# Issuing the two halves of the chunk-state products alternately, head by head, in a hybrid conv + HGRN2 + MoE layer

## What was changed

`state_sums` issues head 0 of chunk 0, head 0 of chunk 1, head 1 of chunk 0 and so on, where it issued four heads of chunk 0 and then four of chunk 1; the state part of `outputs` does the same. The products, their operands and their places are the same. Each of the two last MATMULs of a step raises the semaphore, so that `o_ready` now counts two for each tile. `next_state` now waits for both counts of `dstate_ready` before its first update of a tile, where it waited for one.

```diff
-                for s, out in ((0, pD), (1, pT)):
-                    rows = slice(s * CH, (s + 1) * CH)
-                    for h in range(NH):
-                        last = nc.tensor.matmul(out[:, h * P:(h + 1) * P], scr[rows, (i % 2) * 512 + h * P:(i % 2) * 512 + (h + 1) * P],
-                                                v[rows, i, h * P:(h + 1) * P], start=True, stop=True)
-                    last.then_inc(dstate_ready, 1)
+                for h in range(NH):
+                    at = (i % 2) * 512 + h * P
+                    upper = nc.tensor.matmul(pD[:, h * P:(h + 1) * P], scr[0:CH, at:at + P], v[0:CH, i, h * P:(h + 1) * P],
+                                             start=True, stop=True)
+                    lower = nc.tensor.matmul(pT[:, h * P:(h + 1) * P], scr[CH:P, at:at + P], v[CH:P, i, h * P:(h + 1) * P],
+                                             start=True, stop=True)
+                upper.then_inc(dstate_ready, 1)
+                lower.then_inc(dstate_ready, 1)
...
-                for s in range(2):
-                    at = i * P + s * CH
-                    for h in range(NH):
-                        last = nc.tensor.matmul(pO[s * CH:(s + 1) * CH, cols_of(h)], qd[:, h, at:at + CH],
-                                                c.state[:, s, cols_of(h)], start=False, stop=(s == 1 and h == NH - 1),
-                                                skip_group_check=True)
-                last.then_inc(o_ready, 1)
+                at = i * P
+                for h in range(NH):
+                    left = nc.tensor.matmul(pO[0:CH, cols_of(h)], qd[:, h, at:at + CH], c.state[:, 0, cols_of(h)],
+                                            start=False, stop=h == NH - 1, skip_group_check=True)
+                    right = nc.tensor.matmul(pO[CH:P, cols_of(h)], qd[:, h, at + CH:at + P], c.state[:, 1, cols_of(h)],
+                                             start=False, stop=h == NH - 1, skip_group_check=True)
+                left.then_inc(o_ready, 1)
+                right.then_inc(o_ready, 1)
...
-                dve.wait_ge(dstate_ready, t * 2 * NT + m + 1)
+                dve.wait_ge(dstate_ready, t * 2 * NT + 2 * i + 2)
```

More of the change, by code:

```diff
@@ L717, in gates @@
                     if h == 0:
-                        wait(act, o_ready, t * NT)
+                        wait(act, o_ready, t * 2 * NT)
                         wait(act, keT_psum, t * NT)
@@ L1103, in next_state @@
                 m = 2 * i + s
-                dve.wait_ge(dstate_ready, t * 2 * NT + m + 1)
+                dve.wait_ge(dstate_ready, t * 2 * NT + 2 * i + 2)
                 wait(dve, state_ready, t * 2 * NT + m)
                 if s == 1:
-                    dve.wait_ge(o_ready, t * NT + i + 1)
+                    dve.wait_ge(o_ready, 2 * (t * NT + i + 1))
                 for h in range(NH):
```

## The computation

```python
scores = jnp.einsum('bhncd,bhnsd->bhncs', q_dec, k_inv)
scores = jnp.where(causal, scores, 0.0)
o_intra = jnp.einsum('bhncs,bhnse->bhnce', scores, vh)
k_end = kh * jnp.exp(b_last - b)
chunk_state = jnp.einsum('bhncd,bhnce->nbhde', k_end, vh)
def step(state, inp):
    d_state, a = inp
    return state * a[..., None] + d_state, state
_, s_prev = lax.scan(step, s0, (chunk_state, chunk_decay))
o_inter = jnp.einsum('bhncd,nbhde->bhnce', q_dec, s_prev)
```

## Where the time went without the edit

| | us |
|---|---|
| time, median of 3 runs | 1696.66 |
| the three runs | 1694.56 to 1696.83 |
| span of the profiled execution, first to last instruction | 1691.3 |
| TensorE busy in it | 1543.5 |
| VectorE busy | 1233.8 |
| ScalarE busy | 873.8 |

### Profiler output for the unedited kernel

How to read it: one execution, slowest core, us unless ns; L and a number is a source line. 1 busy time by engine, 2 the same in 40 slices (tenths; PEclk the granted TensorE clock), 3 DMA queues, 4 the chain that set the end, 5 groups by cost and what they waited for, 6 DMA issues and landing times. The chain is left out here.

```text
span 1691.3 us, 23716 instructions
## 1 busy us (share of the span) xinstructions
PE 1543.5 (91%) x7340; PEld 1130.4 (67%) x7342; DVE 1233.8 (73%) x1950; ACT 873.8 (52%) x1529; POOL 367.2 (22%) x395
## 2 busy tenths in 40 slices
PE   2699989999999999999999999847999999999974
PEld 2588846688956788855889766525667767677641
DVE  4589776479885498875497973486688778887737
ACT  2322363423384423474324263246688778887746
POOL 1000000100001000001000011014466667665640
PEclk9999998999999999999999999859999999999997
DMA  9342343233322333332332453169999998789959
GB/s 333 120 149 78 123 156 143 75 100 100 89 99 88 100 100 100 113 100 75 88 99 77 182 156 99 74 241 326 357 299 286 325 290 247 201 247 283 276 114 381
DMA packets 200420, 291.25 MB, mean 172 GB/s; under 512 B 10558, under 2 KB 158171, under 8 KB 200346
## 3 DMA queue, kind: packets, MB, share of 16 engines
q1 hardware_dynamic: 170720, 197.15, 34.0%
q0 software_dynamic: 29360, 92.99, 20.0%
q10 hardware_dynamic: 266, 0.14, 0.0%
HBM read 240.42 MB, written 59.26 MB: 177 GB/s over the span
## 5 line engine op out<-in xcount | busy, mean ns | idle before, releaser
L979 DVE SCALAR_TENSOR_TENSOR cv<-late_rows,taps,cv 128x512 f32<-128x512 f32 x480 | 321.7, 744 | 0.1
L1896 DVE TENSOR_TENSOR w_rest<-wgu,w_high 128x1024 fp32r<-128x1024 f32 x192 | 233.8, 1221 | 89.8 <-ACT w_high L1819 86.4
L1819 ACT ACTIVATE w_high<-wgu 128x1024 fp32r x192 | 201.7, 1054 | 97.0 <-PE pgu L1764 73.3
L497 PE MATMUL bank<-wo,yT 128*128 128x512 f32 x512 | 224.2, 594 | 3.6 <-ACT hT L683 2.5
L468 PE MATMUL bank<-hT_high,tiles_operand 128*128 128x512 f32 x512 | 204.3, 399 | 9.6 <-DVE hT_operand L952 8.5
L469 PE MATMUL bank<-hT_operand,tiles_operand 128*128 128x512 f32 x512 | 203.6, 398 | 0.0
L470 PE MATMUL bank<-hT_high,win_operand 128*128 128x512 f32 x512 | 203.6, 398 | 0.0
L497 PEld LDWEIGHTS bank<-wo,yT 128*128 128x128 f32 x512 | 95.7, 190 | 118.3 <-issue 116.3
L1774 PE MATMUL py<-wd,hTe 128*128 x384 | 172.7, 592 | 1.8 <-DVE hTe L1919 0.9
L1762 PE MATMUL pgu<-w_high,x_high 128*128 128x512 f32 x384 | 156.2, 407 | 3.8 <-DVE x_rest L1911 3.8
L1763 PE MATMUL pgu<-w_rest,x_high 128*128 128x512 f32 x384 | 151.4, 394 | 0.0
(11 more groups left out here) (369 smaller groups left out, 2824.9 us busy)
## 6 DMA issues: line engine op xcount, KB each, us to landing
win<-w_in_in SPq DMA_DIRECT2D x64, 512.0 KB, 5.0
wgu<-w_gate_in SPq DMA_DIRECT2D x32, 1024.0 KB
wgu<-w_up_in SPq DMA_DIRECT2D x32, 1024.0 KB
wd<-w_down_in SPq DMA_DIRECT2D x32, 1024.0 KB
win<-w_in_in SPq DMA_DIRECT2D x16, 1024.0 KB, 5.1
wo<-w_ada_in POOLq DMA_DIRECT2D x6, 2048.0 KB, 9.5
y_dram<-zeros POOLq DMA_DIRECT2D x17, 512.0 KB, 5.7
tiles<-x_in POOLq DMA_DIRECT2D x16, 512.0 KB, 6.1
```

Source lines behind the costliest of these rows:

```text
L497: last = nc.tensor.matmul(out[:], yT[:, w % 2, k, :], wo[:, k, half * 512:(half + 1) * 512], start=(k == 0), stop=(k == KD - 1))
L979: ins = V.scalar_tensor_tensor(out=cv[:, j], in0=u[:, j, w:w + T], scalar=tap, in1=cv[:, j], op0=ALU.mult, op1=ALU.add)
L1819: A(w_high[:, QK * q:QK * q + QK, :], c.wgu[:, bass.ds(slot, 1), QK * q:QK * q + QK, :].rearrange("p a k n -> p (a k) n"), ACT.Copy).then_ ...
L1896: V.tensor_tensor(w_rest[:, part, :], c.wgu[:, bass.ds(slot, 1), part, :].rearrange("p a k n -> p (a k) n"), w_high[:, part, :].bitcast(F3 ...
```

## Expected

TensorE bounds the kernel; savings of 3.17 us in block 0, 3.13 each in blocks 1 and 2, and 2.29 in block 3 make 11.7 us, so 1696.7 becomes 1685.0 us. Own range 1682.5 to 1687.5, full range 1680.2 to 1692.2.

## Timing with the edit

New time over old: 0.9941, so faster.

| | before | after |
|---|---|---|
| time, median of 4 runs each, us | 1695.61 | 1686.04 |
| the runs, us | 1694.28 to 1696.83 | 1683.54 to 1689.14 |
| ratio, 95% interval | | 0.9941, 0.9923 to 0.9959 |

The account below looks back on a forecast made before the run.

Parts of the forecast that it names:

- What bounds: Whole kernel: TensorE, busy 1543.5 of 1691.3 us, has work in hand nearly throughout 240 to 1110 us, so savings move followers forward.
- Counting pitches: State sums and outputs: 16 passes take 12 pitches of about 0.11 us, overlapping at the seam; eight remain if all pair.
- Rival 4: State sums and outputs: alternation loses the present overlap, 16 pitches replace 12; 17.6 us slower, 1714 us; chance 0.06.
- State sums: Each state-sum step on TensorE: all passes pair up, 0.55 us less; bounds 0 and 0.55.
- State outputs: State part of each output step: passes pair up, 1.10 us from 1.58, so 0.48 us less; bounds 0 and 0.48.
- Tile 0's state sums: Four steps: saving worth 0, since outputs wait for VectorE's update; that wait grows from 0.71 to about 1.26 us.
- The stricter wait: First state update waits for both counts of dstate_ready: costs nothing while halves pair; without pairing, 0.88 us later.
- Router's wait in block 3: Before the router's transposes: wait for VectorE's normalised rows grows from 1.09 to some 1.7 us, making tile 3 worth 0 there.
- rival 2: Mixer: one more visit to the 1.2 GHz clock in each block takes back 5.6 us; 1690.6 us; chance 0.10.
- The step from span to median: Whole kernel: the median of the runs stands 5.4 us above the profiled span, so 1696.7 us before the saving.
- Rival 1: State sums and outputs: only the sums pair up, outputs stay at 1.58 us or more; 4.5 us, 1692.2 us; chance 0.08.
- Rival 3: Key-copy and router-row waits give the gain back, or the queue pairs no more; within 3 us, about 1695 us; chance 0.08.

Follow-up runs that it names:

- same_part: Changed kernel, but each step's second half uses the same place of the array as the first, computing other values; 1718.63 us (one run).
- only_outputs: Kernel before with only the state outputs alternating by head, state sums and first update's wait unchanged; 1692.15 us, ratio 0.9973 to before.
- late_wait: Changed kernel with TensorE's wait for the first state update moved behind the output step's score products; 1678.83 us, ratio 0.9901 to before.
- only_sums: Kernel before with only the state sums alternating by head, plus the stricter wait, outputs unchanged; 1693.09 us, ratio 0.9985 to before.
- both_again: The changed kernel itself, unmodified, run and profiled again; 1682.58 us, ratio 0.9941 to before.
- two_heads: Changed kernel, but the halves alternate after two heads (four passes) instead of one; 1682.48 us (one run).

## Review

### Why the prediction was right, point by point

- *What bounds.* Right. TensorE had work in hand nearly everywhere, and 11.0 of the 11.7 us forecast for the stretch of the sums came off at an equal amount of low clock. The savings also lie where they were put: counted from the first state sum, the state sums of blocks 1 to 3 start 4.4, 7.0 and 11.5 us earlier than in before. By then after has one, one and two visits to the lower clock fewer; without their estimated 1.4 us each it is 3.0, 5.6 and 8.7 us, where the forecast had some 3, 6 and 9.
- *Counting pitches.* The count of 12 for the steps of before, against 16 in a row and 8 in pairs, mixes passes with the gaps between them: 16 passes in a row have 15 gaps and eight have 7, and from first to last start the state sums took 13 gaps of 0.11 us and the outputs 12. The forecast does not suffer, since 0.55 and 0.48 us are differences of times. Rival 4's price does: 0.44 us for a step without overlap measured 0.33 and 0.38 in same_part. Its later state update came as priced, 2.09 us behind the step's start instead of 1.20, 0.89 us for 0.88.
- *State sums, 0.55 us each.* Right: 1.72 to 1.16 us, 0.56.
- *State outputs, 0.48 us each.* Right: 1.58 to 1.09 or 1.10 us. The rule of the Trainium skill (TensorE: Matmul & The Clock Gate, Part 3, "The mechanism") that would have cost this half the sum is not borne out here: halves that use the same rows and different columns start within 0.01 us of each other, and only_outputs keeps 1.09 us with nothing else changed. The program order of MATMULs that the same section speaks of does not hold either across the two halves: in the earlier trace rows a pass into `pT` starts at 504.17 and three later starts into `pD` belong to products issued before it. Where both halves take the same place (same_part), one runs after the other.
- *Tile 0's state sums, worth 0.* Right: the wait before its outputs went from 0.71 to 1.30 us (forecast 1.26), and late_wait got it back. In block 0 the worth is also 0, but by a wait that the prediction did not name, the one for the masked scores (1.30 to 1.89 us).
- *The stricter wait, worth nothing.* Off by about 0.04 us each, which is why 1.30 stands in the place of 1.26 and why tile 3's sums gained 0.11 instead of 0.15 us.
- *Router's wait in block 3.* Right as a wait: 1.66 us, forecast 1.7.
- *What was mis-sized.* The tail. I held that the rest of the program would only start earlier. In the first profile of the change TensorE was at 1.2 GHz for 10.2 us behind the router wait, and the tail grew by 4.0 us; in the second, behind the same wait, for 3.4 us, and the tail took 53.7. That is rival 2's mechanism, at one place of its four, and not in each execution. The longer wait isn't shown to be the cause: only_sums has a wait of 1.17 us there, near the 1.09 of before, and the 10.2 us; only_outputs has a wait of 1.58 us and 3.4. The span of the first profile (1687.4 us, forecast 1679.6) would have made the forecast look wrong by 7.8 us, the second (1677.5) right to 2.1. The medians are the better measure: 9.6 us here, 12.8 between the medians of both_again and of before on its chip (10.0 by their ratio of 0.9941), and the forecast of 11.7 lies among them. That the time came within 1.0 us of 1685.0 is in part luck, since the clock moves one execution by more than that.
- *The step from span to median.* I took 5.4 us between the span and the median of the runs from before. In the runs on record an execution's own time stands 1.7 to 3.0 us above its span (1689.14 and 1687.4; 1682.58 and 1679.6). So the span of 1691.3 us belongs to an execution shorter than the median one. It did no harm to the forecast, because the step cancels in the difference.

Rival 1 is refuted by only_outputs. Rival 3 is refuted by the interval of 7.0 to 13.1 us: the waits for the key copies did not grow, and those for the router's rows grew by 1.2 us only. Rival 4 is refuted by the steps of 1.16 and 1.09 us. That the saving at both kinds of step is caused by the pairing is shown by only_sums, only_outputs and same_part together. Why the lower clock comes in one execution and not in another of the same kernel stays open.

### What to carry to other kernels

Where two groups of small products use different rows or different columns of the array, issue them in turns. In this kernel a group's last passes and the next one's first already overlapped at the seam, so look in the timeline for starts of one tile between those of the other, count the pitches, and you have the gain. Then look what each shortened step is queued in front of: nearly half of the state sums' saving (tile 0 and most of tile 3) was gone in a wait that covered work which had no need of it, and moving that wait by eight passes brought 5.4 us more by the estimate at equal clock. Look too at what each step really waits for: block 0's tile 0 waited for another engine's work, and there the move gave nothing. Compare stretches between fixed instructions with the low clock in them counted, not spans.

### What the runs showed of the hardware

- TensorE starts passes of a second half while up to four passes of the first are still ahead of it in the queue (kernel before, two_heads); against turns of one head, groups of two heads cost 0.10 us (state sums) and 0.05 us (outputs) per step, groups of four heads 0.56 and 0.49 us.
- Two halves in the same place of the array did not overlap (2.05 and 1.96 us for 16 passes); side by side by rows they took 1.16, side by side by columns 1.09.
- Two profiles of one kernel differed by 9.9 us of span. From 200 us into the span to 50 us behind the last state sum the one was at 1.2 GHz for 33.0 us (7.2 ahead of the first state sum, 17.1 and 8.7), the other for 45.2 us (9.9, 24.2 and 11.1).
- With products without use in the place of a wait the granted clock was 1.00 in three profiles. Without them it was 0.76 in late_wait and 1.00 in two_heads, so their effect isn't settled.
